# Two-block transformer on one core: both heads of the first block's attentions alternate in row halves, and the order of units around them is changed

### What is the reference?

```python
def stick_breaking_attention(q, k, v):            # 8 heads of 64
    ...
        z = jnp.einsum('bhqd,bhkd->bhqk', qb, kb).astype(jnp.float32) * scale
        log_keep = jnp.where(strict, jax.nn.log_sigmoid(-z), 0.0)
        tail = lax.cumsum(log_keep, axis=3, reverse=True) - log_keep
        log_w = jax.nn.log_sigmoid(z) + tail
        w = jnp.where(strict, jnp.exp(log_w), 0.0)
        outs.append(jnp.einsum('bhqk,bhkd->bhqd', w.astype(v.dtype), vb))

def gla_chunked(q, k, v, log_a):                  # 4 heads, dk 64, dv 128, chunks of 64
    ...
    q_dec = qf * jnp.exp(cum); k_inv = kf * jnp.exp(-cum); k_to_end = kf * jnp.exp(cum_last - cum)
    att = jnp.where(causal, jnp.einsum('bhnck,bhnsk->bhncs', q_dec, k_inv), 0.0)
    o_intra = jnp.einsum('bhncs,bhnsv->bhncv', att, vf)
    d_state = jnp.einsum('bhnck,bhncv->bhnkv', k_to_end, vf)
    ...                                           # states_before: scan over the chunks
    o_inter = jnp.einsum('bhnck,bhnkv->bhncv', q_dec, states_before)
    return (o_intra + o_inter).reshape(b, h, s_len, dv)

def mixing_sublayer(xn, ...):
    proj = xn @ w_in                              # q, k, v, g_q, g_k, g_v, g_r, g_a, two gates
    ...
    o_gla = from_heads(rms(o_gla)) * gla_norm_g * jax.nn.silu(g_r)
    y = (jax.nn.sigmoid(gate_sb + b_gate[0]) * (o_sb @ w_branch_sb)
         + jax.nn.sigmoid(gate_gla + b_gate[1]) * (o_gla @ w_branch_gla))
    return y @ w_out
```

### What was edited?

`mm3_heads` issues the three matmuls of each product for both heads in turn, head 0 in rows 0 to 63 and head 1 in rows 64 to 127. It is used for the scores of the gated attention (`turn`), for the state part of its outputs, and for the scores of the stick-breaking attention, which are now made for both heads together. In `GLA_PLAN` the norms of the first pair stand behind unit `va 1`, and gate unit 6 stands between the outputs and the norms of the second. In the stick-breaking attention two gate units and the next pair's q unit stand between the scores and the first tails, the k unit before the second tails, and the v unit behind them; the products of a pair are made inside the next pair's `SB_R` unit, and its values are turned there too. In the last pair, two gate units stand before the first tails, a branch unit before and one after the second tails, and then the products. The softplus is made in the head's own buffer `ssp` instead of the shared `sl`. The orders of ScalarE and VectorE follow.

```diff
 GLA_PLAN = [("q", 0), ("decay", 0), ("k", 0), ("cumulate", 0), ("va", 0), ("scale", 0), ("vb", 0), ("gate", 0),
             ("turn", 0), ("gate", 1), ("states", 0), ("gate", 2), ("q", 1), ("decay", 1), ("k", 1), ("outputs", 0),
-            ("norms", 0), ("cumulate", 1), ("normed", 0), ("va", 1), ("scale", 1), ("vb", 1), ("normed", 1),
-            ("gate", 3), ("turn", 1), ("gate", 4), ("states", 1), ("gate", 5), ("gate", 6), ("outputs", 1),
-            ("norms", 1), ("gate", 7)]
+            ("cumulate", 1), ("va", 1), ("norms", 0), ("normed", 0), ("scale", 1), ("vb", 1), ("normed", 1),
+            ("gate", 3), ("turn", 1), ("gate", 4), ("states", 1), ("gate", 5), ("outputs", 1),
+            ("gate", 6), ("norms", 1), ("gate", 7)]
...
-BRANCH_BANKS = (0, 1, 3, 4)
+BRANCH_BANKS = (4, 0, 1, 3)
...
+HEAD_ROWS = slice(0, 64), slice(64, 128)
...
+        def mm3_heads(pe, heads, first, done=()):
+
+            for i, (a, b) in enumerate(((0, 0), (1, 0), (0, 1))):
+                for x, (o, w, v) in enumerate(heads):
+                    ins = pe.matmul(o, w[a], v[b], start=first and i == 0, stop=i == 2, skip_group_check=True)
+                    if i == 2 and done:
+                        ins.then_inc(done[0], 1)
+
...
-                for x in range(2):
-                    r = slice(64 * x, 64 * x + 64)
-                    for t in range(NT):
-                        c = slice(t * P, (t + 1) * P)
-                        ins = mm3(pe, bank(5 + x)[:, c], (gqk[r, 2, c], gqk[r, 3, c]), (gqk[r, 0, c], gqk[r, 1, c]),
-                                  t == 0, True, skip_group_check=True)
-                    ins.then_inc(s_gpe, 1)
+                for t in range(NT):
+                    c = slice(t * P, (t + 1) * P)
+                    mm3_heads(pe, [(bank(5 + x)[:, c], (gqk[r, 2, c], gqk[r, 3, c]), (gqk[r, 0, c], gqk[r, 1, c]))
+                                   for x, r in enumerate(HEAD_ROWS)], t == 0, (s_gpe,) if t == NT - 1 else ())
...
             def outputs(p):
                 pe.wait_ge(s_gdv, 1 + 8 * p + 6)
                 for x in range(2):
-                    r = slice(64 * x, 64 * x + 64)
                     for t in range(NT):
                         c = slice(t * P, (t + 1) * P)
                         mm3(pe, bank(5 + x)[:, c], (gtok[:, 2 + 2 * x, c], gtok[:, 3 + 2 * x, c]),
                             (gatr[:, 2 * x, c], gatr[:, 2 * x + 1, c]), t == 0, True, skip_group_check=True)
-                    for n in range(1, 8):
-                        c = slice(n * GCH, (n + 1) * GCH)
-                        ins = mm3(pe, bank(5 + x)[:, c], (gstr[r, 0, n, :], gstr[r, 1, n, :]),
-                                  (gqk[r, 0, c], gqk[r, 1, c]), False, True, skip_group_check=True)
-                    ins.then_inc(s_gpe, 1)
+                for n in range(1, 8):
+                    c = slice(n * GCH, (n + 1) * GCH)
+                    mm3_heads(pe, [(bank(5 + x)[:, c], (gstr[r, 0, n, :], gstr[r, 1, n, :]), (gqk[r, 0, c], gqk[r, 1, c]))
+                                   for x, r in enumerate(HEAD_ROWS)], False, (s_gpe,) if n == 7 else ())
...
                     pe.wait_ge(s_free, A0["branch"])
+                if n == 2:
                     pe.wait_ge(s_sac, 19)
-                    pe.wait_ge(s_r, R0["osb"])
                 for j in range(n - 1, n - 1 + count):
                     dense(U0["branch"] + j, A0["branch"] + 2 * j, [[(0, 4 * m + k, k) for k in range(4)] for m in range(2)],
-                          (lambda k: ogla_pair(k)) if j < 4 else x_tile, banks=BRANCH_BANKS)
+                          x_tile if j >= 4 else ogla_pair if j else fresh(ogla_pair, s_r, R0["ogla"]), banks=BRANCH_BANKS)
 
...
-                def scores(x):
-                    r = slice(64 * x, 64 * x + 64)
-                    z = bank(2 + 3 * x, 3)
+                def scores():
                     for c in (0, 1, 3, 2):
-                        ins = mm3(pe, z[:, CO[c]:CO[c] + T - P * c], (sqk[r, 2, c * P:(c + 1) * P], sqk[r, 3, c * P:(c + 1) * P]),
-                                  (sqk[r, 0, c * P:], sqk[r, 1, c * P:]), c != 3, True, skip_group_check=True)
-                    ins.then_inc(s_spe, 1)
+                        mm3_heads(pe, [(bank(2 + 3 * x, 3)[:, CO[c]:CO[c] + T - P * c],
+                                        (sqk[r, 2, c * P:(c + 1) * P], sqk[r, 3, c * P:(c + 1) * P]),
+                                        (sqk[r, 0, c * P:], sqk[r, 1, c * P:])) for x, r in enumerate(HEAD_ROWS)],
+                                  c != 3, (s_spe,) if c == 2 else ())
...
+                def products(p=p):
+                    pe.wait_ge(s_sdv, 8 * p + 7)
+                    for x in range(2):
+                        for c in range(NT):
+                            ins = mm3(pe, bank(2)[:, c * P:], (svp[:, 0, x, c, :], svp[:, 1, x, c, :]),
+                                      (sspr[:, 0, x, CO[c]:CO[c] + T - P * c], sspr[:, 1, x, CO[c]:CO[c] + T - P * c]),
+                                      x == 0 and c == 0, True, skip_group_check=True)
+                    ins.then_inc(s_spe, 1)
+
+                def values_turned():
+                    pe.wait_ge(s_free, a + 3)
+                    for c in range(NT):
+                        ins = pe.transpose(bank(5)[:, c * P:(c + 1) * P], svf[:, c * P:(c + 1) * P], ident)
+                    ins.then_inc(s_spe, 1)
+
                 if p == 0:
                     units(0, 3)
-                else:
-                    pe.wait_ge(s_sac, A)
-                pe.wait_ge(s_free, a + 3)
-                for c in range(NT):
-                    ins = pe.transpose(bank(5)[:, c * P:(c + 1) * P], svf[:, c * P:(c + 1) * P], ident)
-                ins.then_inc(s_spe, 1)
+                dense(u + SB_R, a + SB_R, full(1), x_tile,
+                      tick=lambda q: products_before() if q == 0 and p else values_turned() if q == 2 else None)
+                products_before = products
                 pe.wait_ge(s_sqk, 2 * p + 2)
                 if p:
                     pe.wait_ge(s_sdv, V)
-                scores(0)
-                units(SB_R)
                 pe.wait_ge(s_sdv, V + 1)
-                scores(1)
-                units(SB_G)
+                scores()
+                units(SB_G, 2)
+                if p < 3:
+                    units(SB_Q)
                 pe.wait_ge(s_sdv, V + 3)
                 tails(0)
-                units(SB_G + 1)
+                if p < 3:
+                    units(SB_Q + 1)
+                else:
+                    branch(1, 1)
                 pe.wait_ge(s_sdv, V + 5)
                 tails(1)
                 if p < 3:
-                    units(SB_Q, 2)
+                    units(SB_V)
                 else:
-                    branch(1, 2)
-                pe.wait_ge(s_sdv, V + 7)
-                for x in range(2):
-                    for c in range(NT):
-                        ins = mm3(pe, bank(2)[:, c * P:], (svp[:, 0, x, c, :], svp[:, 1, x, c, :]),
-                                  (sspr[:, 0, x, CO[c]:CO[c] + T - P * c], sspr[:, 1, x, CO[c]:CO[c] + T - P * c]),
-                                  x == 0 and c == 0, True, skip_group_check=True)
-                ins.then_inc(s_spe, 1)
-                if p < 3:
-                    units(SB_V)
+                    branch(2, 1)
+                    products()
             branch(3, 2)
...
                 def softplus(x):
                     act.wait_ge(s_spe, E + 2 + x)
-                    if p or x:
-                        act.wait_ge(s_sdv, V + 2 if x else V - 4)
-                    z = bank(2 + 3 * x, 3)[:, 0:CW]
-                    chain(act.activation(sl[:, :], z, ACT.Abs))
-                    chain(act.activation(sl[:, :], sl[:, :], ACT.Exp, scale=-1.0))
-                    act.activation(sl[:, :], sl[:, :], ACT.Ln, bias=1.0).then_inc(s_sac, 1)
+                    if p:
+                        act.wait_ge(s_sdv, V - 2 + x)
+                    z, t = bank(2 + 3 * x, 3)[:, 0:CW], ssp[:, x, :]
+                    chain(act.activation(t, z, ACT.Abs))
+                    chain(act.activation(t, t, ACT.Exp, scale=-1.0))
+                    act.activation(t, t, ACT.Ln, bias=1.0).then_inc(s_sac, 1)
 
                 def weights(x):
                     act.wait_ge(s_spe, E + 4 + x)
                     act.activation(ssp[:, x, :], bank(2 + 3 * x, 3)[:, 0:CW], ACT.Exp).then_inc(s_sac, 1)
 
+                def gate_r():
+                    act.wait_ge(s_free, A0["sb"] + SB_PAIR * p + SB_R + 1)
+                    act.activation(sgr[:, 1, :], sgr[:, 0, :], ACT.Sigmoid).then_inc(s_sac, 1)
+
                 hi(u + SB_R)
+                hi(u + SB_G)
                 softplus(0)
-                hi(u + SB_G)
-                softplus(1)
-                act.wait_ge(s_free, A0["sb"] + SB_PAIR * p + SB_R + 1)
-                act.activation(sgr[:, 1, :], sgr[:, 0, :], ACT.Sigmoid).then_inc(s_sac, 1)
-                hi(u + SB_G + 1)
```

(104 more changed lines are left out.)

### What did one profiled run look like?

One profiled execution on the slowest core, in us unless ns is written; L12 is line 12 of the kernel. 1 busy time (PEld: TensorE's weight loads), 2 busy tenths in 40 slices (PEclk: granted clock), 3 DMA queues, 4 the chain that ended last, 5 costly groups with the idle time before them and its releaser, 6 DMA issues.

```text
span 2043.9 us, 24656 instructions
## 1 busy us (share of the span) xinstructions
PE 1959.1 (96%) x9064; PEld 1605.2 (79%) x9064; DVE 1154.6 (56%) x1458; ACT 660.1 (32%) x872; POOL 173.5 (8%) x168
## 2 busy tenths in 40 slices
PE   6999999999999999799999999999999979999997
PEld 4887887777888888588888888887777758888885
DVE  5675666667766633777653254356666766434533
ACT  5225444334333222432322133223333333222221
POOL 2000111120000000240100000100000020000001
PEclk9999999999999999897999999999999989999998
DMA  4211222133323333231233343222222113323321
GB/s 136 73 62 62 63 70 65 62 94 99 96 92 103 95 106 109 93 93 62 96 98 99 98 129 100 96 93 68 62 80 76 52 42 108 102 93 93 99 96 62
DMA packets 55501, 177.64 MB, mean 87 GB/s; under 512 B 5827, under 2 KB 12115, under 8 KB 55292
## 3 DMA queue, kind: packets, MB, share of 16 engines
q1 hardware_dynamic: 46800, 168.32, 26.0%
q10 hardware_dynamic: 8620, 8.18, 1.4%
HBM read 173.26 MB, written 2.13 MB: 86 GB/s over the span
## 4 chain that ended last, share of the span: by engine, by line
PE 86%; DVE 7%; ACT 2%; issue 2%; POOL 1%; DMA 1%; ACTq 0%; POOLq 0%; DVEq 0%
PE ps L408 28%; PE ps L409 27%; PE ps L410 27%; DVE wlo L1091 1%; PE ps L719 1%; PE ps L748 1%; PE ps L731 1%; POOL ssum L1588 1%; DVE rbc L1102 1%; PE ps L598 1%; PE ps L486 0%; PE ps L749 0%; DVE sspr L1107 0%; PE ps L546 0%; DMA lgb<-lngb 0%
## 5 line engine op out<-in xcount | busy, mean ns | idle before, releaser
L408 PE MATMUL ps<-xhi,whi 128*128 128x512 f32 x1592 | 639.8, 402 | 21.1 <-DVE wlo L1091 12.9
L409 PE MATMUL ps<-xhi,wlo 128*128 128x512 f32 x1592 | 624.3, 392 | 0.0
L410 PE MATMUL ps<-xlo,whi 128*128 128x512 f32 x1592 | 624.1, 392 | 0.0
L1091 DVE TENSOR_TENSOR wlo<-raw,whi 128x1024 fp32r<-128x1024 f32 x317 | 408.4, 1288 | 244.9 <-ACT whi L836 243.6
L836 ACT ACTIVATE whi<-raw 128x1024 fp32r<-128x1024 f32 x317 | 333.6, 1054 | 561.2 <-PE ps L410 490.1
L408 PEld LDWEIGHTS ps<-xhi,whi 128*128 128x128 f32 x1592 | 301.6, 189 | 94.8 <-issue 20.3
L410 PEld LDWEIGHTS ps<-xlo,whi 128*128 128x128 f32 x1592 | 301.3, 189 | 64.5
L409 PEld LDWEIGHTS ps<-xhi,wlo 128*128 128x128 f32 x1592 | 301.8, 190 | 60.5 <-issue 2.2
L408 PE MATMUL ps<-mh,whi 128*128 128x512 f32 x512 | 199.3, 389 | 0.0
L409 PE MATMUL ps<-mh,wlo 128*128 128x512 f32 x512 | 199.2, 389 | 0.0
L410 PE MATMUL ps<-mh,whi 128*128 128x512 f32 x512 | 199.2, 389 | 0.0
(11 more groups left out here) (285 smaller groups left out, 2245.3 us busy)
## 6 DMA issues: line engine op xcount, KB each, us to landing
raw<-wst SPq DMA_DIRECT2D x317, 512.0 KB, 3.5
h<-xT ACTq DMA_DIRECT2D x8, 256.0 KB, 6.2
bias<-bias_rows ACTq DMA_DIRECT2D x4, 512.0 KB, 13.2
out<-h SPq DMA_DIRECT2D x8, 256.0 KB, 2.1
oP<-oB ACTq DMA_DIRECT2D x16, 66.0 KB, 2.4
lgb<-lngb ACTq DMA_DIRECT2D x1, 1024.0 KB, 7.3
wsf<-wsT ACTq DMA_DIRECT2D x1, 512.0 KB, 3.5
bsb<-bs ACTq DMA_DIRECT2D x1, 512.0 KB, 5.3
```

The source lines that it names most:

```text
L408: pe.matmul(o, w[0], x[0], start=first, stop=False, **kw)
L409: pe.matmul(o, w[1], x[0], start=False, stop=False, **kw)
L410: return pe.matmul(o, w[0], x[1], start=False, stop=done, **kw)
L1091: dve.tensor_tensor(wlo[:, n % SLOTS, :], raw[:, n % 2, :], whi[:, n % SLOTS, :].bitcast(F32), ALU.subtract).then_inc(s_split, 1)
```

### What were the times without the change?

| what | value |
|---|---|
| median of 3 runs | 2049.28 us (2048.93 to 2051.34) |
| profiled execution: its own time, its span | 2045.61 us, 2043.9 us |
| busy share of the span: TensorE, VectorE, ScalarE, GpSimd | 96%, 56%, 32%, 8% |
| mean granted TensorE clock | 0.975 |
| stick-breaking stage, 170 to 360 us: TensorE busy, granted clock | 179.69 of 190 us, 0.99 |
| outputs of the gated attention, first pair: start; second pair: start | 87.73 us; 141.90 us |
| 147 to 156.5 us: granted clock | 0.52 |
| scores of one head (12 matmuls): first and last start | 238.87 us, 240.77 us |
| a dense unit, 24 matmuls, at full clock | about 5.45 us (one start each 0.227 us) |
| softplus of one head on ScalarE, first operation's start to last one's end | 241.09 to 247.50 us |

### Faster or slower?

The edit saved 1.1% of the run time.

| | before | after |
|---|---|---|
| median | 2050.30 us (4 runs, 2048.93 to 2051.34) | 2027.47 us (4 runs, 2024.76 to 2028.09) |
| profiled execution: span | 2043.9 us | 2023.0 us |
| start of the 3.3 us wait ahead of the output projection of the first block | 410.16 us | 385.26 us |
| from there to the end | 1633.7 us | 1637.7 us |

The ratio is 0.989, 95% interval 0.9877 to 0.9902: 22.8 us faster. Both profiled executions were the fastest of their kernels, so their spans differ by 20.9 us, not 22.8.

A forecast was written before the change was run, and what follows sets the result against it. TensorE was taken to set the end and idle little where the change acts. Cheaper products 11, clock 5, norms 2 and net stalls 7 us sum to 25 us, so 2024 us, range 2012 to 2037.

The forecast's parts named there:

- Stalls of the stick-breaking stage: Waits at the turned values (3.4 us), in the last pair (5.6) and slow clock after (about 3) go: 12 us, net 7.
- The new waits: Stick-breaking stage: scores behind the value split (0.5 us a pair), last pair's uncovered chain, second tails (about 1 us): 5 us.
- Cheaper products: Two heads' 64-row products alternating between row halves: outputs 3.3 us, gated scores 1.8, stick-breaking scores 5.6; together 11 us.
- Clock: Behind the gated attention's outputs, two stretches at 1.2 GHz cost about 4.7 us each; half the drops vanish: 5 us.
- The step that was wrong: Gated attention: with a unit between, the norm products no longer wait for their squares: 2 us gained.
- The way it could have ended slower: Stick-breaking stage: ScalarE delivers weight tiles and freed banks 8 us late per pair, 32 us against 25: 2056 us; slower 0.04.

### Why was the prediction right, and which of its steps was wrong?

The prediction said 2024 us (2012 to 2037), faster; measured were 2027.5 us against 2050.3. That the sum came so near is in part luck, since two of its terms missed by about 9 us each in opposite directions. The main cause is the new order in the stick-breaking stage: alone, without alternating heads and with the old plan of the gated attention, it took 2033.8 us, 16.5 us of the gain. With the alternating heads added the time was 2020.8 us, another 13.0 us gained. The new plan of the gated attention then gave 6.7 us back: 2027.5 us. So -16.5 - 13.0 + 6.7 = -22.8 us. With the heads put back one after the other and the new plan kept, the kernel took 2039.3 us, so the alternation is worth 11.8 us by that pair of kernels.

**Stalls of the stick-breaking stage (forecast: 12 us go, 5 us are new, net 7).** Right in kind, too small in size: the order alone brought 16.5 us. In the trace of before, the last pair's TensorE stood still for 5.6 us and then ran its first branch units at a granted clock of 0.50: two units took from 359.69 to 373.52 us, 13.8 us, where one takes 5.45 us at full clock, so 2.9 us were lost to the clock: 8.5 us together. Why it stood still shows on VectorE, whose timeline before was, in that stretch:

```profile
353.27 1.23 DVE L1091 TENSOR_TENSOR wlo<-raw,whi 128x1024 fp32r<-128x1024 f32 x1
354.41 0.82 DVE L1106 CAST sspr<-ssp 128x1280 fp32r<-128x1280 f32 x1
355.26 1.49 DVE L1107 TENSOR_TENSOR sspr<-ssp,sspr 128x1280 fp32r<-128x1280 f32 x1
356.67 0.68 DVE L1129 TENSOR_TENSOR gate_b<-ps,rbc 128x512 f32<-128x512 f32 x1
357.27 0.42 DVE L1106 CAST xhi<-o_gla 128x512 fp32r<-128x512 f32 x1
...
358.79 0.69 DVE L1107 TENSOR_TENSOR xlo<-o_gla,xhi 128x512 fp32r<-128x512 f32 x1
```

VectorE worked without a break at the first head's weights, while the branch units needed the splits of `o_gla` that stood behind them and ended at about 359.5 us. The changed order does these first. The first pair lost a wait of 1.3 us and a slow stretch (0.66 granted from 180 to 185 us before, 1.00 after), about 3 us. In every pair the order saves about 1.2 us more: 0.3 us of stall, 0.25 us at the turned values, and 0.65 us because the two heads' scores stand together instead of around a dense unit, which the forecast did not see. 8.5 + 3 + 4 x 1.2 = 16.3 us, against 16.5 measured. The new waits were forecast at 5 us and are 3.2: 0.59 us ahead of each pair's scores, and 0.8 us at the last pair's tails, which the order alone did not have and which came with the alternation. The three units between scores and tails covered the chain in the first three pairs, where TensorE waited for no tail.

**Cheaper products (forecast: 11 us).** Near, by two errors that cancel in part. The ratio was taken from products in the dilated attention, 0.073 us against 0.112, and was too modest: measured were 0.059 us for the state part of the outputs, half of before. The length to which it was applied, about 4 us for the scores of two heads, was too long: once they stand together they take 3.57 us, and alternating takes them to 2.13 us, 1.44 us less a pair where 1.4 were forecast. 4 x 1.44 = 5.8, the outputs 2 x 2.46 = 4.9 at full clock (3.3 were forecast), the gated scores 2 x 0.95 = 1.9: 12.6 us. The alternation also costs something that the forecast did not have: with the old plan the norms behind the outputs wait 1.5 us twice, because both heads' outputs now end together, where they waited for nothing before. The Trainium skill, page "TensorEngine Tiling (Array Packing)", section "Tiling Modes", says that different tiles can load weights and multiply in parallel; the trace agrees: the 24 score products of two heads took 2.13 us, the 12 of one head 2.11 us.

**Clock (forecast: half of the two drops behind the outputs goes, 5 us).** The first slow stretch fell from about 10 to 3.4 us: granted over 80 to 110 us was 0.83 before and 0.94 after, 3.3 us of work. With the old plan and alternating heads it was 0.94 too, and with the heads one after the other 0.83, so the shorter outputs did it, not the plan. The second stretch did not shrink: 0.85 over 130 to 165 us before and after. So 3.3 us, not 5. These sizes come from one execution each and are uncertain: with the heads alternating in threes, which changes only the order of the same products, the second stretch was 0.76, 3 us of work more.

**The step that was wrong: the plan of the gated attention (forecast: 2 us gained, since norms with a unit ahead of them wait no longer).** The norms are matmuls that sum the squares which VectorE makes of the outputs. In the kernel before, TensorE had no wait at the norms to lose. What its trace has there are two waits of 1.1 us of the weight loads, while TensorE's matmuls ran on:

```profile
PEld ps L546 <- DVE gatt L1205: 2.2, 2, 1.1
```

Only the alternation makes TensorE wait there, 1.5 us twice, and these waits the new plan does hide. But in the second pair the unit that was put ahead of the norms was taken from ahead of the outputs. TensorE ended its one remaining unit at about 131.8 us, and VectorE was not done with what the second outputs read. Timeline of VectorE after:

```profile
131.95 1.09 DVE L1126 TENSOR_TENSOR gstr<-gst,gstr 128x896 fp32r<-128x896 f32 x1
132.96 0.42 DVE L1125 CAST gatr<-gatt 128x512 fp32r<-128x512 f32 x1
133.41 0.69 DVE L1126 TENSOR_TENSOR gatr<-gatt,gatr 128x512 fp32r<-128x512 f32 x1
134.02 0.42 DVE L1125 CAST gatr<-gatt 128x512 fp32r<-128x512 f32 x1
134.48 0.69 DVE L1126 TENSOR_TENSOR gatr<-gatt,gatr 128x512 fp32r<-128x512 f32 x1
```

TensorE followed at once, after 3.5 us of standing:

```profile
135.22 0.33 PE L411 MATMUL ps<-gatr,gtok 128*128 128x128 f32 x1 [3.45 <-DVE gatr L1126]
```

Its time at 1.2 GHz came right behind, from 136.7 to 146.9 us. Two more waits, 1.3 and 1.1 us, stand at the second pair's transposes (`turn`) and states, behind the first pair's moved norms: VectorE, which takes two reciprocals of 3.35 us in this stretch, is busy for 30.9 of the 32 us from 103 to 135 us. With the old plan put back the kernel took 2020.8 us, 6.7 less; with only gate unit 6 put back ahead of the second outputs, 2022.6 us, on another chip. The prediction added up what each unit would cover and did not ask what it had covered where it stood.

Of the 6.7 us the traces show 3.9: TensorE came to the output projection of the first block at 385.26 us with the new plan and at 381.37 us with the old one. Its waits in the gated attention were 5.9 us with the new plan and 3.0 us with the old one, which is 2.9 of the 3.9 us. The clock does not tell them apart: granted over 20 to 170 us was 0.95 in both. With only gate unit 6 put back the waits were 4.4 us, so by waits each of the plan's two moves costs about half. The other 2.8 us are not in the traces, as the changed kernel's profiled execution was 2.7 us faster than its median.

**The way it could have ended slower** (ScalarE, with both softplus chains ahead of its next weight tiles, delivers them late) did not come: no unit of the stage waited for its weights after the change.

So the sum was near, 25 against 22.8 us, because an order worth 9.5 us more than forecast (16.5 against 7, of which 0.65 us a pair had been booked as cheaper products) made up for a plan that cost 6.7 us where 2 were to be gained.

### What carries over to other kernels?

A dense unit that is moved to cover one wait uncovers another: look at the engine that fills the time of the unit (VectorE here, busy for 30.9 of 32 us) before taking it away: one moved unit uncovered a wait of 3.5 us and hid one of 1.5 us. Where two heads' products alternate, both end together, and what another engine did for the first head beside the second head's products is then waited for. Small products of 64 rows are made in pairs in the two row halves, and it is enough to alternate product by product. In a last round, which has no next round's work to lie in between, put the results that the following stage reads ahead of those that only this one's end reads.

### What did the runs show of the hardware?

Matmuls in different row halves overlap even where they are not neighbours: alternating after each three matmuls took 2.11 us for the scores of two heads, alternating after each one 2.13, and one head after the other 3.57. Even the last overlaps once, where head 0 gives way to head 1: apart from each other, the two take 2 x 2.11 = 4.22 us. The Trainium skill, page "TensorE: Matmul & The Clock Gate", section "Part 2: What happens when you issue a matmul", says that the matmuls stay in program order and only weight loads are pulled ahead; the trace does not agree if that is read as one start after another over both halves. In the kernel that issues three matmuls of head 0 and then three of head 1, the profile shows two matmuls of the first kind starting at 183.44 us, one of each head, ahead of head 0's second at 183.75 us. The measurement decides here.

The same code behind the first block took between 1633.7 and 1638.8 us in the eight profiled kernels. It differs in the clock that is granted around the stretches where TensorE waits at the passage to the second block. In two windows that start 400 us behind the end of the wait ahead of the output projection, the kernel before had

```profile
813.50:913.50 100.00, 86.35 (x361) 68.70 (x360) 66.44 (x65) 39.16 (x53) 33.05 (x17) 0.93 0.29 95
913.50:1013.50 100.00, 96.53 (x429) 81.88 (x428) 69.67 (x81) 29.14 (x38) 15.56 (x10) 0.90 0.24 76
```

and after, for the same code,

```profile
788.60:888.60 100.00, 86.93 (x351) 68.69 (x351) 64.03 (x63) 39.16 (x53) 30.76 (x16) 0.90 0.29 95
888.60:988.60 100.00, 96.53 (x422) 82.15 (x421) 69.29 (x79) 27.57 (x36) 17.94 (x11) 0.88 0.23 70
```

The granted clock is lower by 3 and 2 hundredths over 100 us each, about 5 us: that is enough for the 4 us lost behind the first block, and differences of 2 or 3 us between two kernels are not to be explained from their changed code alone.
